# A wait on SyncE behind the first two transfers of an eight-core decoder block

## The chip, the cores and the metric

The kernel runs on all eight cores of one Trainium2 chip; cores 0 to 3 lie on one die, 4 to 7 on the other. All start together and each computes 128 of the 1024 tokens. Nothing passes between them. The metric is the device time of the slowest core in microseconds (us). Engines are called as the profile calls them: PE (TensorE; PEld is its weight load), DVE (VectorE), ACT (ScalarE), POOL (GpSimd) and SP (SyncE, which here only starts transfers). An engine followed by q is its sequencer, the part that issues transfers and waits.

## The reference

One layer of a decoder block in float32, width 1024, 1024 tokens, batch 1:

```
h  = RMSNorm(x)
[q,k,v of 3 dilated head groups | q,k,v of sliding-window GQA | 2 gates] = h @ W_in
x += (sigmoid(gA) * (dilated(q,k,v) @ W_a) + sigmoid(gB) * (window(q,k,v) @ W_b)) @ W_out
x += CrossAttention(RMSNorm(x), RMSNorm(mem))        # 4 heads, 256 memory tokens
x += relu(RMSNorm(x) @ W_1)^2 @ W_2                  # hidden width 4096
out = RMSNorm(x)
```

What matters here is the first product: the values of the near tokens, h @ W_in for 512 of its columns. The norm's row scale is applied behind the product, so the product itself needs only x, turned so that features lie on partitions and multiplied by the gain g_mix, and the weights.

## The kernel before

**Products.** Every float32 operand is split in two parts, high and low. ACT makes the high part (a copy to a rounded type), DVE the low part (original minus high). A product is then three passes of PE: high by high, high by low weights, low activations by high weights.

**Weights.** They come in 85 chunks of 1 MB (128 partitions by 2048 floats), in the order in which they are used, from the tensor `weights` into the slots `raw[...]`. `split_hi` (ACT, L389) and `split_lo` (DVE, L749) turn each into `w_hi_t` and `w_lo_t`, a ring of three. A slot is loaded again when DVE has split what was in it (SP waits on `w_lo_v`).

**Activations.** `x_feat[k]`, k = 0 to 7, is a block of 128 features by 640 near tokens, 320 KB. ACT's `features_hi(k)` (L412) makes `act_hi`, DVE's `features_lo(k)` (L805) `act_lo`; ACT then squares the block (L418) and DVE adds the squares up (L812) for the norm. `past_raw` (512 KB) holds the past tokens; POOL multiplies it by the gain (L368).

**The first step.** The first chunk comes in two transfers so that work can begin early: its first quarter, 256 KB, with semaphore `first_in`, and the rest, 768 KB, with `raw_in[0]`. ACT splits the first quarter, then feature 1, then the rest in two parts (L379; DVE: L741). PE meanwhile multiplies zeros: six products of 448 columns (each two passes in the trace, L1228), then it waits for `first_in`, multiplies zeros once more (L1232) and begins. For k = 0 to 5 it runs three groups of five products (L1247, L1250, L1253), feature block k against the k-th quarter chunk, for five token tiles into five banks. Behind k = 0 there are two more zero products (L1232). Steps k = 6 and 7 follow tile by tile (L1184, L1185, L1188), with sums of squares between (L1267); these give the row scales, which ACT needs to write out the values `v` (L448). The banks become free with that, and the K1 product (L1201 and on) begins.

**The queue.** SP issues nearly all transfers, in program order, on one hardware queue. ACT issues only g_mix (`g_col`) at the start, one gain later, and a part of the output. SP's order at the start is: feature 0, first quarter of chunk 0, feature 1, rest of chunk 0, features 2 and 3, chunk 1, features 4 to 7, past tokens, chunk 2, positions and frequencies, chunk 3, identity, masks, and then chunks 4 to 84 with some gains and the memory between. No wait stands in SP's program before chunk 3.

Of the kernel before, what the change touches and what calls it, by code (L numbers as in the profile page):

```python
# [147 lines left out]
def hybrid_block(nc, x_turned, x_own, mem, pos, weights, g_mix, g_mem, g_cross, g_mlp, g_final, gate_bias, sink_rows,  # L148
                 dil_mask, swa_mask, freq, identity, out):
    ctx = ExitStack()  # L150
    with ctx:
# [3 lines left out]
        def sem(name):  # L155
            return ctx.enter_context(nc.semaphore(name))

        def overlay(name, words, *layouts):
# [38 lines left out]
        k2T, k3T, v2, v3, qT, qsT, gates, at_hi, at_lo, bt_hi, bt_lo = strided  # L197
        raw = raw + raw_extra
        _, hT_hi, hT_lo = hidden_t
        own_hi, own_lo = sb("own_hi", KD, P, dt=F32R), sb("own_lo", KD, P, dt=F32R)  # L200
        (past_hi, past_lo), (mem_hi,), raw_past = overlay(
# [14 lines left out]
        (ksT, vs), (qxT,) = overlay(  # L216
            "region_swa", 2 * NEAR_TOKENS, [("ksT", F32, NEAR_TOKENS), ("vs", F32, NEAR, P)], [("qxT", F32, KD, P)])
        (sp, pT), (xp, xpT), (hid,), x_feat, (ang, turns_), (_, raw9) = overlay(
            "region_soft", 4 * 3 * WIN, [("sp", F32, 2, 3 * WIN), ("pT", F32, 2, 3 * WIN)],
            [("xp", F32, XH, MEM), ("xpT", F32, 2 * XH, P)],  # L220
# [10 lines left out]
        first_in, first_hi, first_lo = sem("first_in"), sem("first_hi"), sem("first_lo")  # L231
# [55 lines left out]
        @block.sync  # L287
        def _(sy):
            def load(dst, src, signal):
                sy.dma_start(dst, src).then_inc(signal, 16)  # L290

            def load_features(k):
                sy.dma_start(x_feat[k][:, :], x_turned[k * P:k * P + P, 0:NEAR_TOKENS]).then_inc(xf_in[k], 16)

            def load_chunk(c):
                before = RAW_BEFORE[c]
                if before is not None:

                    sy.wait_ge(w_lo_v, 2 * (before + 1))
                elif c >= RAW_MLP + 2:  # L300

                    sy.wait_ge(xpv, 2)
                elif c >= RAW_MLP:

                    sy.wait_ge(w_used, VX[XH - 1] + 1)
                elif c >= RAW_MORE:

                    sy.wait_ge(dpv, PAIRS)
                elif c >= RAW_QUERY and RAW_SLOT[c] == 9:

                    sy.wait_ge(sq_added, KD - 1)
                elif c >= RAW_GATES:

                    sy.wait_ge(w_used, KVS + 1)
                    sy.wait_ge(own_ready, 2)
                sy.dma_start(raw[RAW_SLOT[c]][:, :], weights[c]).then_inc(raw_in[RAW_SLOT[c]], 16)


            load_features(0)
            load(raw[0][:, 0:NCOL], weights[0][:, 0:NCOL], first_in)  # L320
            load_features(1)
            load(raw[0][:, NCOL:CW], weights[0][:, NCOL:CW], raw_in[0])
            load_features(2)
            load_features(3)
            load_chunk(1)
            for k in range(4, KD):
                load_features(k)
            load(past_raw[:, :, :], x_turned.rearrange("(k p) t -> p k t", p=P)[:, :, NEAR_TOKENS:], past_in)
            load_chunk(2)
            load(pos_t[:, :], pos, rope_in)  # L330
            load(freq_t[:, :], freq.partition_broadcast(P), rope_in)
            load_chunk(3)
            load(ident[:, :], identity, const_in)
            load(sink_t[:, :], sink_rows, mask_in)
            load(dmask[:, :], dil_mask, mask_in)
            load(smask[:, :, :], swa_mask, mask_in)
            for c in range(4, N_CHUNK):
                if c == RAW_LESS - 2:

                    sy.wait_ge(past_split, 1)  # L340
                    load(gain[1][:, :], g_mem.partition_broadcast(P), gain_in[1])
                    load(gain[0][:, :], g_cross.partition_broadcast(P), gain_in[0])
                    sy.wait_ge(tr_done, TURN["ks1"] + 1)
                    load(mem_tile[:, :], mem[0:P, :], mem_in)
                    load(xn[1][:, :], mem[P:MEM, :], mem_in)
                elif c == GATE + 5:

                    sy.wait_ge(xn_done, XN_M[1])
                    load(x_res[:, :], x_own, res_in)
                    load(gain[1][:, :], g_mlp.partition_broadcast(P), gain_in[1])  # L350
                elif c == RAW_LESS + 2:

                    sy.wait_ge(w_used, RAW_LESS - 3)
                    load(gates[:, :], gate_bias.partition_broadcast(P), bias_in)
                load_chunk(c)

            sy.wait_ge(xn_done, XN_GAINED[1] + 1)
            sy.dma_start(out[:, OUT_ACT:D], xn[0][:, OUT_ACT:D]).then_inc(out_done, 16)
            sy.wait_ge(out_done, 32)
# [1407 lines left out]
```

## Time and profile before

| | us |
|---|---|
| median of 3 runs | 407.31 (406.95 to 407.70) |
| profiled execution, whole | 406.89 |
| its span, slowest core | 405.1 |
| spans of the eight cores | 404.5 to 405.1 |

| engine | busy us | share of the span |
|---|---|---|
| PE | 397.4 | 98% |
| PEld | 333.3 | 82% |
| DVE | 312.3 | 77% |
| ACT | 271.0 | 67% |
| POOL | 3.4 | 1% |

The span runs from the first to the last instruction of a core; what lies around it (here 1.8 us) belongs to the time too. The transfers bring 98.6 MB, in the mean 243 GB/s. The timeline shows each group of instructions with its start, its length and, in brackets, how long the engine was idle before it and what ended that; where ACT or PE waited "<-DMA", the instruction's start is the moment at which a transfer had landed. A core's windows view gives the rate of its transfers in a stretch. As the weights of one core are its own copy, these rates are those of that core alone.

### The profile page before, as it was taken

Reading aid. Unit: us, or ns where it says so; the run is one execution under the profiler, and the core shown is the slowest. Engines: PE = TensorE matmul, PEld = TensorE weight load, DVE = VectorE, ACT = ScalarE, POOL = GpSimd, SP = SyncE. Lnnn points to the kernel's source line nnn. Section 1 sums busy time; section 2 is a strip of 40 time slices with the busy share of each in tenths; the row PEclk is TensorE's granted clock in tenths of the full one; section 3 lists DMA queues with packets and bytes.
Section 4 is the critical chain, followed back from the end, with each engine's and each line's share of the span. In section 5 each row is a group of like instructions: output and inputs, shape, how many; then the busy total and the mean of one; then the engine's idle time right before and its main releaser. Section 6 shows DMA issues by size and latency. Waiting matters only on the chain.

```text
span 405.1 us, 5856 instructions; the slowest of 8 cores (404.5 to 405.1 us)
## 1 busy us (share of the span) xinstructions
PE 397.4 (98%) x2293; PEld 333.3 (82%) x2293; DVE 312.3 (77%) x445; ACT 271.0 (67%) x366; POOL 3.4 (1%) x7
## 2 busy tenths in 40 slices
PE   8999999999999999999999999999999999999993
PEld 4888888988877777777799898989988888888883
DVE  1798867469987748799864789874469988998885
ACT  3683714266654487877793757886568988888772
POOL 0020000000000000000000000000000000000000
PEclk9999999999999999999999999999999999999999
DMA  7989340069993933987679999999499999999901
GB/s 176 331 313 333 128 143 0 2 176 296 299 354 132 282 125 116 254 240 222 210 222 315 346 332 277 329 283 328 155 269 317 341 341 340 329 342 337 336 17 52
DMA packets 17051, 98.64 MB, mean 243 GB/s; under 512 B 2304, under 2 KB 3584, under 8 KB 6144
## 3 DMA queue, kind: packets, MB, share of 16 engines
q1 hardware_dynamic: 16592, 97.55, 75.1%
q10 hardware_dynamic: 432, 0.73, 0.9%
q8 instruction: 18, 0.29, 0.3%
q14 instruction: 9, 0.07, 0.1%
HBM read 97.74 MB, written 0.52 MB: 243 GB/s over the span
## 4 chain that ended last, share of the span: by engine, by line
PE 96%; DVE 2%; ACT 1%; issue 0%; POOL 0%; DVEq 0%; POOLq 0%
PE bank L1201 16%; PE bank L1208 15%; PE bank L1203 14%; PE bank L1169 6%; PE bank L1184 5%; PE bank L1185 5%; PE bank L1188 5%; PE bank L1650 4%; PE bank L1641 4%; PE bank L1646 4%; PE bank L1495 2%; PE bank L1496 2%; PE bank L1228 2%; PE bank L1497 2%; PE bank L1214 2%; PE bank L1250 2%
## 5 line engine op out<-in xcount | busy, mean ns | idle before, releaser
L749 DVE TENSOR_TENSOR w_lo<-raw,w_hi 128x1024 fp32r<-128x1024 f32 x168 | 196.6, 1220 | 39.1 <-ACT w_hi L389 38.0
L389 ACT ACTIVATE w_hi<-raw 128x1024 fp32r<-128x1024 f32 x168 | 167.6, 1052 | 29.5 <-PE bank L1497 7.8
L1201 PE MATMUL bank<-w_hi,own_hi 128*128 128x512 f32 x208 | 79.9, 402 | 0.0
L1203 PE MATMUL bank<-w_hi,own_lo 128*128 128x512 f32 x176 | 68.8, 391 | 0.0
L1208 PE MATMUL bank<-w_lo,own_hi 128*128 128x512 f32 x208 | 55.8, 390 | 0.0
L1208 PEld LDWEIGHTS bank<-w_lo,own_hi 128*128 128x128 f32 x208 | 39.0, 188 | 8.4
L1201 PEld LDWEIGHTS bank<-w_hi,own_hi 128*128 128x128 f32 x208 | 38.9, 188 | 8.4 <-issue 1.2
L1203 PEld LDWEIGHTS bank<-w_hi,own_lo 128*128 128x128 f32 x176 | 33.1, 188 | 6.2
L1184 PE MATMUL bank<-w_hi,mem_hi 128*128 128x256 f32 x64 | 18.5, 289 | 0.0
L1495 PE MATMUL bank<-mem_hi,w_hi 128*128 128x256 f32 x64 | 18.4, 287 | 0.0
L877 DVE TENSOR_TENSOR rope_a<-bank,cos_t 128x512 f32<-128x512 f32 (+1 forms) x18 | 10.4, 578 | 10.3 <-PE bank L1188 7.0
L1185 PE MATMUL bank<-w_lo,mem_hi 128*128 128x256 f32 x64 | 18.1, 283 | 0.0
L1497 PE MATMUL bank<-mem_hi,w_lo 128*128 128x256 f32 x64 | 18.1, 283 | 0.0
L1496 PE MATMUL bank<-mem_lo,w_hi 128*128 128x256 f32 x64 | 18.1, 283 | 0.0
L1188 PE MATMUL bank<-w_hi,mem_lo 128*128 128x256 f32 x64 | 18.1, 283 | 0.0
L1641 PE MATMUL bank<-w_hi,hT_hi 128*128 128x512 f32 (+1 forms) x68 | 17.4, 378 | 0.0
L1646 PE MATMUL bank<-w_hi,hT_lo 128*128 128x512 f32 (+1 forms) x68 | 17.3, 377 | 0.0
L1650 PE MATMUL bank<-w_lo,hT_hi 128*128 128x512 f32 (+1 forms) x68 | 17.3, 377 | 0.0
L399 ACT ACTIVATE pT<-bank 128x512 f32<-128x512 f32 (+1 forms) x20 | 9.4, 514 | 11.6 <-PE bank L1169 11.6
L1201 PE MATMUL bank<-w_hi,act_hi 128*128 128x512 f32 x40 | 15.8, 394 | 0.0
L1184 PE MATMUL bank<-w_hi,act_hi 128*128 128x256 f32 (+1 forms) x50 | 15.7, 313 | 0.0
L1203 PE MATMUL bank<-w_hi,act_lo 128*128 128x512 f32 x40 | 15.6, 390 | 0.0
(210 smaller groups left out, 687.0 us busy)
## 6 DMA issues: line engine op xcount, KB each, us to landing
raw<-in_weights SPq DMA_DIRECT2D x84, 1024.0 KB, 10.9
x_feat<-in_x_turned SPq DMA_DIRECT2D x8, 320.0 KB, 11.3
gates<-in_gate_bias SPq DMA_DIRECT2D x1, 1024.0 KB, 9.7
raw<-in_weights SPq DMA_DIRECT2D x1, 768.0 KB, 9.1
past_raw<-in_x_turned SPq DMA_DIRECT2D x1, 512.0 KB, 15.9
gain<-in_g_mem SPq DMA_DIRECT2D x1, 512.0 KB, 12.4
gain<-in_g_cross SPq DMA_DIRECT2D x1, 512.0 KB, 13.2
mem_tile<-in_mem SPq DMA_DIRECT2D x1, 512.0 KB, 12.9
```

Of the source, the lines that this page charges most:

```text
L389: act.activation(w_hi_t[c % W_RING][:, cols], raw[RAW_SLOT[c]][:, cols], ACT.Copy).then_inc(w_hi, 1)
L749: dve.tensor_tensor(w_lo_t[c % W_RING][:, cols], raw[RAW_SLOT[c]][:, cols], w_hi_t[c % W_RING][:, cols].bitcast(F32), ALU.subtract).then_i ...
L1184: pe.matmul(dst, hi, whi, start=first, stop=False)
L1185: pe.matmul(dst, hi, wlo, start=False, stop=False)
L1188: return pe.matmul(dst, lo, whi, start=False, stop=last)
L1201: pe.matmul(dst, hi[:, 4 * part + k, :], whi, start=part == 0 and k == 0, stop=False)
L1203: pe.matmul(dst, lo[:, 4 * part + k, :], whi, start=False, stop=False)
L1208: ins = pe.matmul(dst, hi[:, 4 * part + k, :], rows(c, k)[1], start=False, stop=low_ready is None and part == 1 and k == 3)
L1495: pe.matmul(dst, whi[:, cols], mem_hi[:, k, :], start=k == 0, stop=False)
L1641: pe.matmul(dst, hT_hi[:, i % 2, k, :], rows(c, k)[0][:, cols], start=k == 0 and (i == 0 or last and half == 1), stop=False)
L1646: pe.matmul(dst, hT_lo[:, i % 2, k, :], rows(c, k)[0][:, cols], start=False, stop=False)
L1650: ins = pe.matmul(dst, hT_hi[:, i % 2, k, :], rows(c, k)[1][:, cols], start=False, stop=k == 3 and (last or i == FB - 2 and half == 1))
```

## The change

SP waits for the first quarter of chunk 0 before it goes on. Feature 0 and that quarter are issued as before; feature 1, the rest of chunk 0 and every other transfer of SP is issued only when `first_in` has reached 16, that is, when the quarter has landed. Nothing else changes: the same transfers, in the same order, and the same programs of the other engines.

```diff
             load_features(0)
             load(raw[0][:, 0:NCOL], weights[0][:, 0:NCOL], first_in)
+
+            sy.wait_ge(first_in, 16)
             load_features(1)
             load(raw[0][:, NCOL:CW], weights[0][:, NCOL:CW], raw_in[0])
             load_features(2)
```

## Rows read from the trace of the kernel before

**Rows 1.** Cores view: span and mean granted TensorE clock of two cores
```profile
core 1: 405.1 us, clock 0.998
...
core 2: 405.1 us, clock 0.999
```

**Rows 2.** Page: busy tenths in 40 slices (10.1 us each), and the chain's shares
```profile
PE   8999999999999999999999999999999999999993
...
DMA  7989340069993933987679999999499999999901
...
PE 96%; DVE 2%; ACT 1%; issue 0%; POOL 0%; DVEq 0%; POOLq 0%
```

**Rows 3.** Timeline of core 1: start us, us, engine line, x count [idle before]
```profile
8.07 0.63 ACT L379 ACTIVATE w_hi<-raw 128x512 fp32r<-128x512 f32 x1 [3.27 <-DMA raw<-in_weights]
...
8.90 0.65 PE L1232 MATMUL bank<-zeros 128*128 128x288 f32 x2
...
9.17 1.53 PE L1247 MATMUL bank<-w_hi,act_hi 128*128 128x512 f32 x5
...
13.35 1.46 PE L1247 MATMUL bank<-w_hi,act_hi 128*128 128x512 f32 x5
```

**Rows 4.** Timeline of core 2: the opening
```profile
0.74 0.37 SPq L293 DMA_DIRECT2D x_feat<-in_x_turned  x1
...
1.64 0.42 SPq L293 DMA_DIRECT2D x_feat<-in_x_turned  x1
...
8.54 0.63 ACT L379 ACTIVATE w_hi<-raw 128x512 fp32r<-128x512 f32 x1 [3.79 <-DMA raw<-in_weights]
...
8.56 0.75 PE L1232 MATMUL bank<-zeros 128*128 128x288 f32 x2 [0.75 <-DMA raw<-in_weights]
...
9.32 1.39 PE L1247 MATMUL bank<-w_hi,act_hi 128*128 128x512 f32 x5
```

**Rows 5.** Timeline of the weight loads, core 1 and then core 2
```profile
6.79 0.34 PEld L1228 LDWEIGHTS bank<-zeros 128*128 128x128 f32 x1 [0.41 <-issue]
...
6.91 0.19 PEld L1228 LDWEIGHTS bank<-zeros 128*128 128x128 f32 x1 [0.19 <-issue]
```

**Rows 6.** Windows of core 1: length, busy time of engines, PEclk, DMA share, GB/s
```profile
0.00:1.50 1.50, 0.10 (x1) 0.10 (x1) 0.00 (x0) 0.32 (x1) 0.81 (x6) 1.00 0.00 0
...
0.00:6.50 6.50, 5.10 (x7) 2.52 (x8) 0.89 (x1) 2.31 (x3) 0.81 (x6) 1.00 0.68 91
...
1.50:4.00 2.50, 2.50 (x4) 1.27 (x5) 0.00 (x0) 1.19 (x3) 0.00 (x0) 1.00 1.37 203
...
4.00:6.00 2.00, 2.00 (x4) 0.81 (x3) 0.89 (x1) 0.81 (x1) 0.00 (x0) 1.00 0.30 18
...
8.00:12.00 4.00, 4.00 (x17) 2.90 (x16) 1.73 (x3) 2.28 (x4) 0.00 (x0) 1.00 1.04 416
```

**Rows 7.** Windows of core 7, the same columns
```profile
0.00:5.20 5.20, 3.80 (x5) 1.85 (x6) 0.00 (x0) 2.13 (x3) 0.81 (x6) 1.00 0.61 124
...
8.00:12.00 4.00, 4.00 (x18) 3.14 (x18) 1.47 (x2) 0.83 (x1) 0.00 (x0) 1.00 0.96 261
...
0.00:12.20 12.20, 10.80 (x30) 6.61 (x31) 2.46 (x3) 3.78 (x5) 0.81 (x6) 1.00 0.81 197
```

**Rows 8.** Timelines of core 4 (first row) and core 7: the second step
```profile
12.76 1.38 PE L1247 MATMUL bank<-w_hi,act_hi 128*128 128x512 f32 x5 [0.60 <-ACT w_hi L379]
...
12.20 1.58 ACT L379 ACTIVATE w_hi<-raw 128x512 fp32r<-128x512 f32 x2 [2.85 <-DMA raw<-in_weights]
...
12.98 1.39 PE L1247 MATMUL bank<-w_hi,act_hi 128*128 128x512 f32 x5
```

**Rows 9.** Timeline of core 7: chunk 1, row scales, first product of K1
```profile
17.50 2.01 ACT L389 ACTIVATE w_hi<-raw 128x1024 fp32r<-128x1024 f32 x2 [2.27 <-DMA raw<-in_weights]
...
37.72 2.43 ACT L448 ACTIVATE v<-bank,rs 128x512 f32<-128x512 f32 x4 [1.08 <-DVE rs L786]
...
38.79 0.39 PE L1201 MATMUL bank<-w_hi,act_hi 128*128 128x512 f32 x1
```

## The prediction

> **What bounds the kernel now.** I read the times by core first: the program runs on eight cores and counts the slowest. Cores 1 and 2 are last with 405.1 us each [rows 1]; the other six end 0.1 to 0.6 us earlier. The profiled execution took 406.89 us for a span of 405.1 us, so 1.79 us lie outside the span; the three timed runs have a median of 407.31 us (406.95 to 407.7), 0.42 us above the profiled one. I sum changes on the profiled one and add them to the median.
>
> The chain of work that ended last is 96% PE [rows 2]. In the slices of the span its digit is 9 everywhere but in the first, the opening, and the last, where the final norm and the store are [rows 2]. So the kernel costs what stands ahead of the first real product plus a constant. The timelines of the opening show this: the first product (L1247) starts at 9.17 us on core 1 and 9.32 on core 2, the second step at 13.35 on core 1 [rows 3, 4]. Core 2 ends level with it, so its second step is level too. What can change is therefore the start of the first step, the gap to the second, and any later place where data or a split comes too late.
>
> The two slowest cores are held by different things. On core 2 PE has finished its zero products and stands until the first weight piece lands at 8.54 (0.75 us of recorded idle time at L1232) [rows 4]. On core 1 the piece has landed by 8.07, but the zero products last until 8.90 [rows 3]. They last longer there because at 6.79 us core 1 still loads the zero weights in 0.34 us, while core 2 at 6.91 has its last load and needs 0.19 [rows 5]. The granted clock is recorded as 1.00 in this stretch [rows 6]; by the load times core 1 was at the lower of the clock's two levels (1.2 GHz), core 2 at the higher (2.4).
>
> **What the change does, part by part.** It adds one wait on SP and nothing else. No byte, no instruction of PE, ACT, DVE or POOL changes. Feature block 0 (320 KB) and the first weight piece (256 KB) are asked for as before, at 0.74 and 1.17 us. Behind the wait stand, in SP's order: feature 1 (now issued at 1.64 us [rows 4]), the 768 KB rest of chunk 0, features 2 and 3, chunk 1, features 4 to 7, the past block, chunk 2, the position and mask loads, and all later chunks. The g_col load is on ACT's queue and doesn't move.
>
> *When the first piece lands.* This is the unknown of the case, called x. The DMA rates of core 1 have a hole: 203 GB/s from 1.5 to 4 us, 18 GB/s from 4 to 6, and 416 from 8 to 12 [rows 6]. Up to 6.5 us the core had moved 6.5 us x 91 GB/s = 0.59 MB [rows 6], which is feature 0 and the first piece together (0.33 + 0.26 MB); yet the piece was complete only at 8.07 [rows 3]. So bytes of the later transfers went ahead of its last ones. With nothing queued behind it, it should land when 0.59 MB are through: by the rows about 6.5 us on core 1, and on core 7, which had moved 5.2 x 124 GB/s = 0.64 MB by 5.2 us [rows 7], about 5 us. If the hole itself came from the later requests, x would be near 4.4 (0.59 MB at the 203 GB/s of 1.5 to 4 us, from 1.5 us: 1.5 + 2.9). If it has nothing to do with the queue, x stays at up to 8.5. I take 5 to 6.5 us, as bytes moved is the row nearest to it, and keep 4.4 and 8.5 as ends.
>
> *What an earlier piece gives.* Core 2 could start the first step when its zero products end. Its last zero load at full pace is at 6.91 us [rows 5] and a product takes 0.37, so PE could go on at about 7.7 and start the step at about 8.4 us, 0.9 earlier than 9.32. Core 1 gains nothing: its zero products end at 8.90 whatever x is. The slowest core then is core 1, which ended level with core 2. In an execution in which core 2's kind of wait is the longest, the gain is some tenths: in this one 9.32 against 9.17, or **-0.15 us**; and as the second step was level on both, less than that may come of it. I book -0.1 to -0.2 us, the second in the sum.
>
> *What the wait costs the second step.* It needs the rest of chunk 0. On core 4 ACT's split of it is already what PE waits for, 0.60 us of idle time ahead of the second step; on core 7 ACT picks it up at 12.20 and the step begins at 12.98 [rows 8]. So a landing at y allows the step at y + 0.78. Only a y above 13.35 - 0.78 = **12.57 us** makes a core later than core 1 is now; the latest in the trace is core 7 with 12.20. After the change feature 1 is issued at x + 0.05. From the first issue at 0.74 to the first bytes behind 1.5 us (0 GB/s until then) it takes at least 0.76 us [rows 4, 6]; I take 0.9, so bytes flow again at x + 0.9. Feature 1 and the rest of chunk 0 are 1.11 MB; at 261 to 416 GB/s (8 to 12 us on cores 7 and 1 [rows 6, 7]) this is 4.3 to 2.7 us. Bytes out of order come on top: core 7 had moved 12.2 x 197 = 2.40 MB when a sum of 1.70 MB in order was complete [rows 7], 0.70 MB ahead. Part of that was there before the hole ended, and a queue that starts empty sheds it; I take half, 0.35 MB or 0.8 to 1.3 us. Core 7: 5.2 + 0.9 + 4.3 + 1.3 = 11.7. Core 1: 6.5 + 0.9 + 2.7 + 0.8 = 10.9. Both are under 12.57, so the cost is **0**, with 0.9 us of cover on core 7. With the whole disorder (another 1.3 us) core 7 lands at 13.0 and costs 0.4 us.
>
> *What it costs later.* SP starts its long row 3.4 to 4.9 us later than now, but that isn't the delay of the data: little moved from 4 to 6 us anyway. The bytes resume at x + 0.9 = 6.1 to 7.4 us instead of about 5.2 to 6.5: the whole stream is late by about 0.9 us. SP's issues don't hold it up, since they run ahead of the data (feature 1 is asked for at 1.64 now [rows 4], while core 1 had moved no more than the bytes of the two first transfers by 6.5 [rows 6]). The first to feel the delay is chunk 1, which ACT takes up at 17.50 on core 7 after waiting for it, and behind which stand ACT's splits of features 4 to 7 and DVE's work up to the row scales. On core 7 these come at 37.72 (v) and PE uses the first of them at 38.79, which leaves 1.07 - 0.61 for the first v (2.43 us for four) = 0.46 us [rows 9]; and core 7 may lose 0.37 us more before it is as late as core 1 (12.98 against 13.35). Together 0.83 us against a delay of 0.9: **0 to +0.1 us**. Chunk 2, past block and later chunks: ACT and POOL take them in an order that moves along, and SP's later issues wait for DVE to free slots, and the DMA digits of the span's slices (10.1 us each) fall from 9 in the fourth to 3, 4, 0 and 0 in the next ones [rows 2]: from 40.5 us on there is idle time to catch up in.
>
> Sum: -0.15 + 0 + 0.05 = **-0.1 us**. The profiled execution would go from 406.89 to 406.79 us; with the 0.42 us by which the median lies above it, the forecast is **407.2 us**.
>
> **Two rules of the Trainium skill against this.** *DMA: Bandwidth & Descriptors*, section "Queues, rings and completion order", says that each DMA engine consumes descriptors in the order of its ring, though a later one may finish writing before an earlier one. By the first half the piece would land no earlier for an empty queue behind it (rival B); the 0.59 MB by 6.5 us against a landing at 8.07 speaks for the second half. The same page, "Rules for kernel authors", advises issuing a transfer early and waiting late, so that the fixed cost of a transfer lies beside other work. Here that cost would be met once more; my 0.9 us from issue to first bytes is this trace's row for part of it.
>
> **Rivals.** *A, forecast:* piece earlier, the data behind still in time. 406.5 to 408.0 us, chance 0.74.
>
> *B, slower: the piece lands hardly earlier, so the wait only delays the rest.* x stays near 8 us on at least one core (8.54 on core 2 now). Then bytes resume at 8.9 to 9.4, the rest of chunk 0 lands at 8.9 + 2.7 + 0.8 = 12.4 at the high rate and 8.9 + 4.3 + 1.3 = 14.5 at the low one; the second step goes to 13.2 to 15.3, 0 to 2 us late, in the middle +1.1, and the row scales add about +0.4. It decides from x above about 7.3 us on a core with the low rate (7.3 + 0.9 + 4.3 = 12.5). Time 408.2 to 409.7, **408.8**. For it: the hole is on both sorts of cores at the same moment (18 GB/s on core 1 from 4 to 6 us; core 7 had moved only 0.64 MB by 5.2), which looks like a property of the start rather than of the order. Against it: the byte sums. A second hole after the restart would have the same result, and I count it here. Chance 0.21.
>
> *C, faster by more than 0.8 us:* the cores' late zero products would have to end earlier too, which the wait can't do, or some later stall of PE would have to vanish; PE has none of that size [rows 2]. About 406.3. Chance 0.05.
>
> *D, no effect on the piece, and everything behind it hidden:* within A's range, 407.3; its chance is in A's.
>
> **How the numbers follow.** A measurement of this kernel can tell about 0.2% (0.8 us) from no change. Faster by more is C, 0.05; within is A with D, 0.74; slower is B, 0.21. The range has to reach into B: down to 406.4 (the 0.9 us of core 2 in full, were no core late for another reason), up to 408.7, the middle of B, so that some 0.10 lie above and 0.05 below. A alone spans 406.5 to 408.0.
>
> **What would show it.** In the profile after, SP's issue of feature 1 must stand at x: 5 to 6.5 us if I'm right, 7.3 or more for B. The idle time of PE at L1232 must be gone. The rest of chunk 0 must be picked up by ACT before 12.6 us on every core, and the second L1247 step stand at 13.4 or earlier on the slowest core. The first L1201 product must follow v without idle time; a PE stall before it would say that the chunk 1 chain was the dearer one. A DMA stretch below 100 GB/s after x would be the second hole. Wrong altogether: a slowest core whose second step begins after 14 us, or a difference that arises behind 40 us.

## The result, and the profile after

The changed kernel takes 410.27 us in the median of six runs (409.89 to 410.86); the kernel before, on the same chip, 407.27 us. The ratio is 1.0078, with a 95% interval of 1.0068 to 1.0088: **slower, by 3.0 us from median to median and by 3.2 us by the ratio**. I had forecast 407.2 us, a range from 406.4 to 408.7, and 0.21 for slower; even the upper end of rival B, 409.7, lies below the measured time. On some chips many executions were disturbed (some cores at a lower clock, and the time some 20 us longer or more), of the kernel before too, and on one chip all of them, so that three runs were repeated on another; all times below are of undisturbed ones, and with each stands the ratio to the kernel before on its own chip.

The page and the cores view after: the page's first line, its DMA and clock digits, the shares of the chain (here DMA has a share, which it had not in [rows 2]), then the span and mean granted clock of cores.

```profile
span 408.9 us, 5856 instructions; the slowest of 8 cores (403.6 to 408.9 us)
...
PEclk9998999999999999999999999999999999999999
DMA  5999550039994633756559998999399999999901
...
PE 87%; DMA 4%; DVE 3%; ACT 3%; issue 1%; SPq 0%; DVEq 0%
```

```profile
core 0: 403.6 us, clock 0.996
core 1: 408.2 us, clock 0.992
core 2: 408.9 us, clock 0.993
core 3: 404.0 us, clock 0.997
core 4: 405.0 us, clock 0.998
core 5: 407.9 us, clock 0.992
core 6: 405.1 us, clock 0.997
core 7: 405.9 us, clock 0.995
```

In the kernel before the cores lay within 0.6 us (404.5 to 405.1). Now one half is hurt: cores 1, 2, 5 and 7 end at 405.9 to 408.9, the others at 403.6 to 405.1. Cores 1, 2, 5 and 7 are the ones that got the first piece late. The granted clock of cores 1, 2 and 5 is lower too. Timeline of core 1, which answers to [rows 3]: start, length, engine and line (moved by two), idle time before.

```profile
6.48 0.33 SPq L293 DMA_DIRECT2D x_feat<-in_x_turned  x1
6.48 0.63 ACT L381 ACTIVATE w_hi<-raw 128x512 fp32r<-128x512 f32 x1 [1.64 <-DMA raw<-in_weights]
...
8.37 1.53 PE L1249 MATMUL bank<-w_hi,act_hi 128*128 128x512 f32 x5
...
14.26 1.58 ACT L381 ACTIVATE w_hi<-raw 128x512 fp32r<-128x512 f32 x2 [2.48 <-DMA raw<-in_weights]
...
15.03 1.75 PE L1249 MATMUL bank<-w_hi,act_hi 128*128 128x512 f32 x5 [2.21 <-ACT w_hi L381]
...
20.14 1.30 PE L1249 MATMUL bank<-w_hi,act_hi 128*128 128x512 f32 x5
```

The first piece comes at 6.48 us, 1.59 earlier than in [rows 3], and feature 1 is asked for at once. The first step begins 0.80 us earlier, as core 1's zero products ended earlier in this execution. Then the rest of chunk 0 comes at 14.26 where it came at 11.18, and PE idles 2.21 us before the second step. And the second step takes 20.14 - 15.03 = 5.11 us instead of 3.58 (13.35 to 16.93 in the kernel before). The two rows of core 1 in the kernel before:

```profile
11.18 1.58 ACT L379 ACTIVATE w_hi<-raw 128x512 fp32r<-128x512 f32 x2 [1.22 <-DMA raw<-in_weights]
...
16.93 1.30 PE L1247 MATMUL bank<-w_hi,act_hi 128*128 128x512 f32 x5
```

The windows of core 1 after, answering to [rows 6], tell why (the last three columns are PEclk, DMA share, GB/s):

```profile
6.50:8.50 2.00, 2.00 (x8) 1.11 (x6) 0.69 (x1) 0.61 (x1) 0.00 (x0) 1.00 0.00 0
9.00:12.00 3.00, 3.00 (x14) 2.44 (x14) 0.19 (x1) 0.83 (x1) 0.00 (x0) 1.00 1.03 286
12.00:15.00 3.00, 0.82 (x5) 0.51 (x4) 0.78 (x2) 0.74 (x2) 0.00 (x0) 1.00 0.95 290
15.00:20.10 5.10, 5.07 (x15) 4.06 (x16) 3.43 (x4) 3.25 (x4) 0.00 (x0) 0.67 1.01 344
```

For 2 us behind the ask nothing moves at all; then the rate is 286 GB/s, where it was 416 from 8 to 12 us in the kernel before. Behind the stall the mean granted clock is 0.67: part of the stretch at the full level (2.4 GHz), part at the half (1.2). So core 1 loses, against [rows 3], -0.80 (earlier start), +2.48 (first to second step: 15.03 - 8.37 = 6.66 instead of 4.18) and +1.53 (clock), together +3.21 us; its span grew by 3.1. Core 2, the slowest, stands 1.07 us before the second step, keeps its clock there and pays later. It takes up chunk 1 at 20.46 (17.07 before), so DVE's sums of squares are late, PE stands again, and then the clock falls. Its rows after, then two of the same core before, then its window from 38 to 41.5 us after:

```profile
14.87 1.39 PE L1249 MATMUL bank<-w_hi,act_hi 128*128 128x512 f32 x5 [1.07 <-ACT w_hi L381]
...
20.46 2.01 ACT L391 ACTIVATE w_hi<-raw 128x1024 fp32r<-128x1024 f32 x2 [3.34 <-DMA raw<-in_weights]
...
35.47 1.05 PE L1269 MATMUL bank<-ones,x_sq 128*128 128x1 f32 x8 [0.61 <-DVE x_sq L814]
...
43.10 0.39 PE L1203 MATMUL bank<-w_hi,act_hi 128*128 128x512 f32 x1
```

```profile
33.26 0.95 PE L1267 MATMUL bank<-ones,x_sq 128*128 128x1 f32 x8
...
39.23 0.39 PE L1201 MATMUL bank<-w_hi,act_hi 128*128 128x512 f32 x1
```

```profile
38.00:41.50 3.50, 3.50 (x10) 2.75 (x11) 3.00 (x10) 1.04 (x3) 0.00 (x0) 0.54 1.03 356
```

So core 2 is 14.87 - 13.35 = 1.52 us late at the second step and 35.47 - 33.26 = 2.21 us late at the sums. From there to the first K1 product it needs 43.10 - 35.47 = 7.63 us instead of 5.97, another 1.66 us that go with the clock. Together these are 3.87 us, and its span grew by 3.8.

### The profile page after: what moved, and what is told of

Same layout as the page of the kernel before. It is cut to its first block, busy times and chain, and to the rows that moved or that the text cites. A ratio compares the mean times of both kernels' runs of the same rounds, so it can differ in the third digit from the quotient of the medians.

```text
span 408.9 us, 5856 instructions; the slowest of 8 cores (403.6 to 408.9 us)
## 1 busy us (share of the span) xinstructions
PE 399.6 (98%) x2293; PEld 334.3 (82%) x2293; DVE 312.3 (76%) x445; ACT 271.2 (66%) x366; POOL 3.4 (1%) x7
## 4 chain that ended last, share of the span: by engine, by line
PE 87%; DMA 4%; DVE 3%; ACT 3%; issue 1%; SPq 0%; DVEq 0%
PE bank L1203 16%; PE bank L1210 15%; PE bank L1205 13%; PE bank L1171 6%; PE bank L1186 4%; PE bank L1187 4%; PE bank L1190 4%; DMA raw<-in_weights 4%; PE bank L1652 4%; PE bank L1643 4%; PE bank L1648 4%; PE bank L1497 2%; PE bank L1498 2%; PE bank L1499 2%; PE bank L1216 2%; DVE x_sq L814 1%
## 5 line engine op out<-in xcount | busy, mean ns | idle before, releaser
L1187 PE MATMUL bank<-w_lo,act_hi 128*128 128x256 f32 (+1 forms) x50 | 15.9, 319 | 0.0
L1190 PE MATMUL bank<-w_hi,act_lo 128*128 128x256 f32 (+1 forms) x50 | 15.8, 317 | 0.0
## 6 DMA issues: line engine op xcount, KB each, us to landing
x_feat<-in_x_turned SPq DMA_DIRECT2D x8, 320.0 KB, 10.1
```

The lines of the kernel that those rows point to most:

```text
L1187: pe.matmul(dst, hi, wlo, start=False, stop=False)
L1190: return pe.matmul(dst, lo, whi, start=False, stop=last)
```

## Experiments

The theories. **Dry queue:** the wait empties the queue, and what has to be there early (rest of chunk 0, chunk 1) comes later. **Left behind:** a core that asks anew while another one's long row of transfers is already moving gets nothing, or next to nothing, for 2 us (in each pair 0/1, 2/3, 4/5, 6/7 one core got its piece early, the other late: 4.76 and 6.48, 4.66 and 6.56, 5.30 and 6.15, 5.31 and 6.28 us). **Late row:** it is only the moment that counts at which SP asks. **Clock:** half of the loss is PE's clock behind the stall, not the stall.

### One cause taken out: the clock

```diff
-PAUSE, PAUSE_COLS = (2,), 192
+PAUSE, PAUSE_COLS = (7,), 192
```

> The kernel after with seven zero products in place of two between the first and the second step (0.33 us each, so 1.6 us more of work for PE in the place where the late cores stand idle). Theory 'clock' (1.5 us of the 3.0 are lost because PE's granted clock falls to half for 3.4 us behind the stall, as the windows show on cores 1 and 5 at 0.63 to 0.72 and on core 2 at 0.54): the second step takes 3.6 us on all cores again instead of 5.1 on cores 1 and 5, and although cores that had no stall become 1.6 us slower (404 to 405 us plus 1.6), the slowest core improves, 408 to 409.3 us. Rival 'stall only' (the fall of the clock costs little or comes anyway): 410.3 us or, as the cores without a stall stay below it, no change; 410 to 411.

408.63 and 408.68 us (two executions), ratio 1.0040 (1.0016 to 1.0064). PE is given more to do, and the kernel gets about 1.6 us faster than the change. The second step of core 1 takes 18.38 - 14.89 = 3.49 us again, with the rest of chunk 0 as late as before (ACT picks it up at 14.12):

```profile
12.07 2.44 PE L1234 MATMUL bank<-zeros 128*128 128x192 f32 x14
...
14.89 1.39 PE L1249 MATMUL bank<-w_hi,act_hi 128*128 128x512 f32 x5 [0.38 <-ACT w_hi L381]
...
18.38 1.30 PE L1249 MATMUL bank<-w_hi,act_hi 128*128 128x512 f32 x5
```

```profile
15.00:20.00 5.00, 5.00 (x23) 4.13 (x24) 3.28 (x4) 2.77 (x4) 0.00 (x0) 1.00 0.98 328
```

The granted clock is 1.00 where it was 0.67. Cores 6 and 7 end last, with 406.8 us each; neither stands idle, as the added zero products last until their second step at 14.99. Core 1, which lost 1.53 us behind its stall in the change, goes from 408.2 to 406.5. So about 1.5 of the 3.2 us are the clock's; on core 1 the rest is time for which PE has no data.

### Where in the row the wait stands

Behind the rest of chunk 0:

```diff
-            sy.wait_ge(first_in, 16)
             load_features(1)
             load(raw[0][:, NCOL:CW], weights[0][:, NCOL:CW], raw_in[0])
+            sy.wait_ge(first_in, 16)
```

> The wait stands two transfers later: feature 1 and the rest of chunk 0 (1.11 MB) are asked for at 1.6 and 2.1 us as in the kernel before, and only feature 2 and what follows waits for the first piece. Theory 'empty queue' (the loss comes from the stretch in which the late cores have nothing in flight, 0 GB/s from 6.5 to 8.5 us on core 1 after the change): the two transfers fill that stretch, the rest of chunk 0 is picked up before 12.2 us on all cores, no stall of PE ahead of the second step, 407.0 to 407.8 us. Rival 'late row' (the loss comes from SP's whole row being asked for 3 to 5 us later, whatever is in flight): chunk 1 is still taken up after 19 us on the late cores, and the time is 409 us or more.

407.85, 407.96, 408.34 and 408.64 us, ratio 1.0024 (1.0010 to 1.0038). Neither expectation had it: the second step is on time (ACT picks the rest of chunk 0 up at 9.98 to 11.59 us), yet 1.0 us is lost. The two slowest cores of the profiled execution, 0 and 2, get chunk 1 at 18.09 and 18.32, and the loss is the second one of core 2 above. Rows of core 0, and its window from 36 to 39 us:

```profile
18.09 2.01 ACT L391 ACTIVATE w_hi<-raw 128x1024 fp32r<-128x1024 f32 x2 [2.40 <-DMA raw<-in_weights]
...
33.11 1.05 PE L1269 MATMUL bank<-ones,x_sq 128*128 128x1 f32 x8 [0.36 <-DVE x_sq L814]
```

```profile
36.00:39.00 3.00, 3.00 (x10) 2.33 (x9) 2.52 (x9) 0.91 (x3) 0.00 (x0) 0.57 1.03 352
```

A stall of 0.36 us is followed by a stretch at little more than half the clock. Core 2 has 0.56 in the same stretch, with no idle time recorded: its sums begin at 33.27 us, no later than the 33.26 before, and only the clock makes it late. So there are two places at which late data hurts, and each can cost its stall and a fall of the clock. The fall doesn't always come: in the run with two waits, below, core 3 stands 1.06 us at the sums and keeps 1.00. Nor does it need the wait: in 2 of 39 undisturbed executions of the kernel before one core ends at 406.1 or 406.2 us with a mean granted clock of 0.994; where in these it fell no trace shows.

Behind chunk 1 (the wait stands three transfers further down again):

```diff
-            sy.wait_ge(first_in, 16)
...
             load_chunk(1)
+            sy.wait_ge(first_in, 16)
```

> The wait stands five transfers later than in the change: 3.5 MB (features 0 to 3, chunks 0 and 1) are asked for by about 4.5 us, and only features 4 to 7, the past block, chunk 2 and the rest wait for the first piece (6 to 9 us). Theory 'row of data' (the wait costs only as far as it lets the queue run dry or brings the first needed data late): nothing runs dry, chunk 1 is taken up at 16 to 17.5 us as before, no stall at the sums, 406.9 to 407.5 us, a ratio within 0.1% of 1. Rival 'late row' (any delay of SP's later asks counts, through features 4 to 7 and the past block, which in the kernel before are asked for at 4.5 to 8.3 us): about +1 us as with the wait behind the rest of chunk 0 (408.2 us there).

406.74 to 407.85 us, ratio 1.0001 (0.9988 to 1.0014): nothing. Chunk 1 is taken up at 15.76 to 16.81 us. The late ask for everything behind chunk 1 is free.

### The same wait on another event

```diff
-            sy.wait_ge(first_in, 16)
+            sy.wait_ge(xf_hi, 1)
```

> SP waits for ACT's split of feature 0 (xf_hi 1) in place of the first piece. In the kernel after, that split starts at 3.9 to 4.9 us and takes 0.83, so all cores go on at 4.7 to 5.7 us, within 1 us of each other, where the first piece let them go at 4.66 to 6.56. Theory 'left behind' (a core that asks anew while others are already served waits for them): the gap between the ask and the first bytes is under 1.5 us on all cores, the rest of chunk 0 lands by 12.5 us, 407 to 408 us. Rival 'late row' (only the moment counts): cores that go on at 5.3 us now (4 and 6) had no stall at all, so this also gives about 407 to 408; it would be separated by a core that goes on at 5 us and still has a gap of 2 us, which the first excludes and which would mean that the gap belongs to the restart itself.

406.87 to 410.72 us, ratio 1.0034 (0.9991 to 1.0077): an interval that holds 1, wide since the executions differ. In the profiled one seven cores ask at 4.74 to 5.09 us and have no stall at the second step. Cores 1 and 7 ask at 4.74 and 4.90 with their piece about landed, and bytes flow from about 5.6 us on. Core 4 asks at 5.58, the last, with its piece already there. It sees nothing for 2 us and gets the rest of chunk 0 at 13.51 (core 3, level with it at 406.1 us, loses its time at the sums):

```profile
5.50:7.50 2.00, 2.00 (x4) 0.81 (x3) 1.49 (x2) 0.57 (x2) 0.00 (x0) 1.00 0.00 0
7.50:9.00 1.50, 1.50 (x5) 0.80 (x4) 0.00 (x0) 0.00 (x0) 0.00 (x0) 1.00 0.70 226
```

### All cores at one moment

The wait of the change, and then one for ten fills on POOL, so that all cores restart at 7.1 us:

```diff
             sy.wait_ge(first_in, 16)
+            sy.wait_ge(past_mul, 10)
...
+            for n in range(10):
+                pool.memset(past_gain[:, 0:4, :], 0.0).then_inc(past_mul, 1)
+                pool.wait_ge(past_mul, n + 1)
```

ACT's own wait on `past_mul`, much later, is raised by the number of fills, here and below.

> The wait of the change, and behind it a second one on POOL, which first fills ten times 512 columns of a buffer that it writes over later, one behind the other (the ten fills are to last until about 6.6 us). So all eight cores restart their transfers at one moment, 6.6 to 7 us, with nothing in flight. Theory 'left behind': no core is ahead, so all cores see first bytes 0.8 to 1.2 us after the ask, none the 2.4 us of cores 1, 2, 5 and 7; the rest of chunk 0 then lands on all cores between 12 and 13.5 us, and the time is 408 to 409.5 us, under the 410.3 of the change although the mean start is later. Rival 'slow restart' (a core that asks after 6 us with an empty queue needs 2.4 us by itself): 0 GB/s for 2 us on all eight cores, the rest of chunk 0 at 13.5 us or later everywhere, 410 us or more.

One execution only, 410.32 us, spans 405.7 to 408.5. The gap is as "left behind" said: on all eight cores the first bytes come 0.9 to 1.1 us behind the ask at 7.13 to 7.14, on core 1 as here:

```profile
7.14:8.00 0.86, 0.86 (x4) 0.43 (x3) 0.00 (x0) 0.00 (x0) 0.00 (x0) 1.00 0.00 0
8.00:9.00 1.00, 1.00 (x6) 0.81 (x5) 0.00 (x0) 0.00 (x0) 0.00 (x0) 1.00 0.86 192
```

But the time is above the 408 to 409.5 expected. The rest of chunk 0 is picked up at 13.38 to 14.75 us, 6.3 to 7.6 us behind the ask, where the late cores of the change needed 7.2 to 7.8: in the mean 0.6 us sooner, though the first bytes come about 1 us sooner. So the 2 us gap is real, and it isn't what costs most. That a core which gets its first bytes sooner shares the next ones with the others is my reading of this, and argued only.

The same without the wait for the piece, with four fills (all ask at 3.58 us) as in this edit, and with seven (5.33 us):

```diff
-            sy.wait_ge(first_in, 16)
+            sy.wait_ge(past_mul, 4)
```

> In place of the first piece, SP waits for four fills of 512 columns on POOL (0.58 us each in the run with ten, so until about 3.6 us), a moment that is the same on all cores and lies ahead of the stretch from 4 to 5.5 us in which no core moves much. Feature 0 and the first piece are still under way, so the queue is never empty. Theory 'left behind and dry queue' (the change costs through an empty queue at 4.7 to 6.6 us and through cores that restart at different moments): first piece earlier than before or the same (6 to 8 us), the rest of chunk 0 by 12.5 us, chunk 1 by 17.6 us, 407.0 to 407.8 us. Rival 'late row': the asks are 2 us later than before, against 3 to 5 us in the change, so +1.2 to +2 us, 408.4 to 409.2 us.

> The fixed delay with seven fills on POOL (until about 5.3 us), the same moment on all cores, with no wait for the piece. It lies between 3.6 us (no cost, 406.9 us) and 7.1 us (410.3 us). Theory 'data of chunk 0 must be asked for early enough' (a threshold): first bytes about 1 us behind the ask on all cores; rest of chunk 0 at 11.6 to 12.8 us (6.3 us from ask to pick-up were the least with 7.1 us), PE stalls of 0 to 0.3 us ahead of the second step, 407.0 to 408.0 us. Rival 'linear' (each microsecond of delay costs its share of the 3.3 us at 7.1): from 3.6 us on 0.95 us per us, 408.5 us.

Four fills: 406.43 to 407.01 us, ratio 0.9995 (0.9982 to 1.0009), no difference. Seven fills: 407.64 to 409.31 us, ratio 1.0039 (1.0024 to 1.0055). Core 5 with four fills, where the rest of chunk 0 came last, and core 6 with seven, the slowest core there:

```profile
3.58 0.33 SPq L293 DMA_DIRECT2D x_feat<-in_x_turned  x1
...
11.45 1.58 ACT L384 ACTIVATE w_hi<-raw 128x512 fp32r<-128x512 f32 x2 [3.05 <-DMA raw<-in_weights]
...
13.05 1.46 PE L1252 MATMUL bank<-w_hi,act_hi 128*128 128x512 f32 x5
```

```profile
5.33 0.33 SPq L293 DMA_DIRECT2D x_feat<-in_x_turned  x1
...
14.11 1.58 ACT L384 ACTIVATE w_hi<-raw 128x512 fp32r<-128x512 f32 x2 [4.72 <-DMA raw<-in_weights]
...
14.88 1.40 PE L1252 MATMUL bank<-w_hi,act_hi 128*128 128x512 f32 x5 [1.20 <-ACT w_hi L384]
```

With asks at one moment the loss is 0 at 3.6 us, 1.6 at 5.3 (0.0039 x 407.1) and 3.2 at 7.1 (410.32 - 407.1, one execution). In its times that is the rival "linear", and my 407.0 to 408.0 us for 5.3 is refuted. But it isn't one slope. In the profile with 5.33 us seven cores stand 0.22 to 1.49 us before the second step, and none loses its clock; with 7.13 seven stand 1.86 to 3.11 us and lose it, the eighth stands 1.66 us and keeps it. The rest of chunk 0 itself is picked up at 12.7 us in the mean of the cores with 5.33 and at 14.1 with 7.13, 1.3 us later for 1.8 us of delay; the clock adds the rest.

How late may an ask be? The rest of chunk 0 is there 6.3 to 8.8 us behind it (11.59 to 14.11 with 5.33), and PE can use it 0.78 us later; before, core 1's second step stood at 13.35. With the longest of these times the ask must come by 13.35 - 0.78 - 8.8 = 3.8 us, an estimate for the worst core. It isn't a sharp limit: seven cores asked at 4.74 to 5.09 in the run that waits for the split, four at 4.66 to 5.31 in the change, and none of them stood before the second step.

### A second wait, behind the rest of chunk 0

```diff
             load(raw[0][:, NCOL:CW], weights[0][:, NCOL:CW], raw_in[0])
+            sy.wait_ge(raw_in[0], 16)
             load_features(2)
```

> The change and a second wait: SP asks for feature 2 and what follows only when the rest of chunk 0 has landed. So a core that is let go early has 1.11 MB in its queue and no more, and runs dry at about 9 to 10 us. Theory 'left behind' (late cores get nothing while an early one moves its long row): the late cores (asked at 6.1 to 6.6 us) see first bytes no later than 8.7 us and then higher rates, so their rest of chunk 0 is picked up 1 us earlier than the 13.5 to 14.3 us of the change, 12.5 to 13.3; PE's stall ahead of the second step shrinks to under 1.2 us, but chunk 1 comes later still and PE stalls at the sums, so the whole is slower, 411 us or more. Rival (the 2.3 us belong to the late core alone): first bytes at 8.7 to 9 us and the pick-up at 13.5 to 14.3 us as in the change.

413.56 and 413.65 us (two executions), ratio 1.0162 (1.0133 to 1.0192). The early cores run dry at 9 us. Core 2 asks at 6.46 as before; its first bytes come after 8 us, but the rest of chunk 0 at 12.11 instead of 14.09:

```profile
6.50:8.00 1.50, 1.50 (x4) 0.65 (x3) 0.69 (x1) 0.60 (x1) 0.00 (x0) 1.00 0.00 0
...
9.00:12.00 3.00, 3.00 (x14) 2.44 (x13) 0.87 (x1) 0.83 (x1) 0.00 (x0) 1.00 0.85 347
```

On the four late cores it comes 5.6 to 6.0 us behind the ask, where it took 7.2 to 7.8. So 1.5 to 2 us of this landing are transfers that are asked for behind it, of this core and of others; taking them away moves the loss to chunk 1 (21.99 us on core 2), and there it is larger. Which of the two, its own or the others' transfers, counts for how much isn't separated.

What is left of the theories: "late row" holds for what is needed soon (the rest of chunk 0, chunk 1) and not for what stands behind it; an empty queue isn't needed for a loss, as the wait behind the rest of chunk 0 shows; "left behind" is there in the rows, and its price is not measured by itself; the clock is half of it.

### Was there a gain to be had?

The delay to 3.6 us brings the piece earlier (picked up at 4.80 to 7.31 us, against 6.30 to 8.54), at no cost. Then the zero products alone hold the first step. One of them less, with the delay and without it:

```diff
-WARM, WARM_COLS = 6, 448
+WARM, WARM_COLS = 5, 448
```

> The fixed delay to 3.6 us and five zero products in place of six ahead of the first step. In the run with the delay and six of them the first piece is picked up at 4.8 to 7.3 us, while the zero products last until 7.8 to 9.0, so they alone hold the first step on every core. One product less is 0.37 us per pass pair at the high clock and twice that at the low one. Theory 'two holders' (piece and zero products hold the first step together; the delay takes the piece away, so that the zero products can be cut): 406.2 to 406.7 us, a ratio of 0.998 to 0.999. Rival 'the clock rises later for it, or the rest of chunk 0 holds': within 0.1% of the kernel before.

> The kernel before with five zero products, nothing else. There the first piece is picked up at up to 8.5 us, so the cores that get it late stand at L1232 instead. Theory 'two holders': the slowest core begins at about 8.5 + 0.8 = 9.3 us as before, 406.8 to 407.2 us, within 0.1%, and behind the kernel with delay and five products by 0.3 to 0.6 us. Rival 'zero products alone': the same gain as there, 406.2 to 406.7.

With the delay 406.42, 406.42, 406.46, 406.57, 407.20 and 408.00 us, ratio 0.9994 (0.9983 to 1.0005); without it 406.63 to 407.72, ratio 0.9996 (0.9985 to 1.0006). The medians, 406.52 and 407.02, lean as "two holders" had it, the profiles too: without the delay three cores stand at L1232 for 0.41 to 0.47 us, with it none. But both intervals hold 1, and neither kernel can be called faster than the one before.

## Why the prediction was wrong

**Bound by PE, and what is lost early is lost for good: right.** Core 1 lost 3.21 us by 20.14 us and 3.1 in all; core 2 3.87 us by the first K1 product and 3.8 in all. That everything behind the first product is a constant was not: both lost 1.5 us or more to the clock behind it.

**When the first piece lands: right, within 0.4 us.** "I take 5 to 6.5 us": SP's asks stand at 4.66 to 6.56. The hole is not made by the requests behind: core 1 moves 31 GB/s from 4 to 6.5 us with nothing queued behind the piece. The byte count (0.59 MB by 6.5 us) was the right row, and ring order, the rule named for rival B, did not keep the piece from coming earlier.

**What an earlier piece gives: unseen.** The idle time at L1232 is gone as foretold. But core 2's zero products lasted until 9.04 in this execution, so its first step began at 9.31, as late as before. The booked -0.15 us did not show.

**"What the wait costs the second step: 0": this is the step that failed.** Its form was right (a landing at y, the step 0.78 later: 14.26 and 15.03), its sum for y was not. I put 10.9 us for a core with x = 6.5; it was 14.26. Of the 3.4 us, 1.5 are the gap to the first bytes (2.4 us instead of 0.9: feature 1 is asked for at 6.48, the bytes start near 8.9), and most of the rest the rate: I gave the late core 416 GB/s, the rate it has at 8 to 12 us when both queues have been full all along, and it got 286 from 9 to 12. It isn't a rate that a core has by itself: before, from 9 to 12 us, core 1 moved 423 GB/s beside core 0 with 280; after, 286 beside 336. I had paired the late ask with the high rate and the early one with the low; behind the ask the opposite holds, core 0 with its ask at 4.76 moves 328 GB/s while core 1 moves nothing:

```profile
4.00:6.50 2.50, 2.50 (x8) 1.21 (x7) 1.33 (x2) 1.35 (x2) 0.00 (x0) 1.00 0.34 75
6.50:8.50 2.00, 2.00 (x9) 1.26 (x8) 0.16 (x1) 0.75 (x1) 0.00 (x0) 1.00 0.88 328
```

The third term, bytes out of order, was about right with 0.35 MB: from the ask to the landing core 1 moved 7.76 us x 200 GB/s = 1.55 MB (window 6.50 to 14.26) for the 1.11 it needed, 0.44 MB more, and core 2 7.52 x 177 = 1.33 MB, 0.22 more. The prediction had named its own sign of being wrong altogether, a second step after 14 us on the slowest core; it stands at 14.22 to 15.03 on the four late cores.

**"The whole stream is late by about 0.9 us": wrong.** Chunk 1 came 3.0 to 3.4 us late on cores 1 and 2, and 1.6 to 2.0 on cores 7 and 5. I also named the wrong next place, the row scales with 0.46 us of cover; the sums of squares on PE (L1269) come first.

**The clock was not in the sum at all.** PE's full clock was taken for a constant of the kernel. Behind the stalls of 2.15 and 2.21 us before the second step (cores 5 and 1), and behind the one of 0.61 at the sums (core 2), about 1.5 us more were gone; behind those of 1.07 and 1.21 before the second step (cores 2 and 7) nothing was. That makes half of the result.

**Rival B** had the right sign and place and the wrong condition: it decided "from x above about 7.3 us", and cores with 6.15 to 6.56 us were late already. The Trainium skill's advice (*DMA: Bandwidth & Descriptors*, "Rules for kernel authors") to issue early and wait late was the rule that counted, and the trace agrees: the first bytes came 2.4 us behind core 1's new ask, with no other work of the queue to lie beside. I had priced it with 0.9 us.

## What to carry to other kernels

A wait that is meant to let one transfer go first must be priced by the landing of the next transfer that is needed, counted from the new ask, with the rate that a late core gets while others run. Look up how long before its use each transfer is asked for now: here some 9 us before it is picked up, of which the first 2 could be given away for nothing, while 3.7 cost 1.6 us and 5.5 cost 3.2. And where PE is always busy, a stall can cost more than its length: look at the granted clock behind it.

## What the runs showed of the hardware that was not expected

- With nothing in flight, first bytes come 0.9 to 1.1 us behind the ask if all cores ask at one moment (7.13 us). A core that asks 0.8 to 1.9 us after the other one of its pair gets little or nothing for some 2 us: in the change cores 1 and 2 move 0 GB/s from 6.5 to 8.5 us, cores 5 and 7 move 12 and 18.
- In every pair of cores 0/1, 2/3, 4/5 and 6/7 one gets the first piece at 4.66 to 5.31 us and the other at 6.15 to 6.56 in the profiled execution of the change; which of the two it is changes from run to run.
- The cores of a pair don't move the same: before, from 9 to 12 us, 280 and 423 GB/s (cores 0 and 1), 415 and 296 (2 and 3), 268 and 417 (4 and 5), 412 and 253 (6 and 7), together 665 to 711. The higher rate belongs to the core that got its first piece late.
- In the change all eight cores move 0 to 41 GB/s from 4.5 to 5 us, on six of them with nothing queued behind the first piece; before, with a full queue, cores 1, 2, 5 and 6 moved 0 in that stretch and the others 57 to 117. What this hole is stays open.
- Behind a stall of 2.2 us the mean granted clock was 0.67 over 5.1 us; behind one of 0.36 us with one-column products after it, 0.57 over 3 us; with zero products in the gap and a stall of 0.38 us, 1.00. Before the second step stalls of 0.17 to 1.66 us were followed by no fall in these traces and those of 1.86 to 3.11 us by one; at the sums those of 0.25, 0.36, 0.61 and 1.44 us were, and those of 0.84 and 1.06 were not.
